# Attention on one Trainium2 core: the order of transposes, dense pieces and reads in a block of queries

## Chip, cores, metric

One core of one Trainium2 chip runs the kernel. The metric is the device time of one execution in microseconds (us); of several executions the median is taken.

## What is computed

One step of a hybrid encoder: a prompt of 1024 frames (with 16 meta tokens ahead of it) and 32 further frames of a running stream go through one input projection, a retention branch and an attention branch with forget gates, a merge and an MLP. All data are float32. The part that the change touches is the attention of one head:

```python
def fox_attend(q, k, v, cq, ck, allowed):
    s = jnp.einsum('bhqd,bhkd->bhqk', q.astype(jnp.float32), k.astype(jnp.float32)) * (FOX_DIM ** -0.5)
    s = s + cq[..., :, None] - ck[..., None, :]
    s = jnp.where(allowed, s, NEG_INF)
    p = jax.nn.softmax(s, axis=-1)
    return jnp.einsum('bhqk,bhkd->bhqd', p, v.astype(jnp.float32))
```

There are 8 heads of 128 channels, 8 blocks of 128 prompt queries and one block of 32 sample queries. Block j of the prompt sees 16 meta keys and the keys of blocks 0 to j; the sample block sees 512 cached keys and its own 32.

## The kernel before

Every engine has its own program, written out by hand, and semaphores tie them together; no scheduler moves anything. Dense products are kept near float32 accuracy by splitting both operands into a high and a low part and adding three products on TensorE (PE).

The eight heads of attention run one after the other (`for head in range(FH)` on PE, line 913). In between stand the dense products of other outputs (a retention input and two gates), cut into 27 pieces a head of 8 matmuls each (`piece`, whose matmuls are at L281). They fill PE while the softmax of a block is made elsewhere. For block j of a head the work goes like this:

- **PE, `scores`** (L870, for the sample block L873 and L874): scores of block j into PSUM.
- **VectorE (DVE), `maxes`** (L1483 to L1486): adds the decay and the mask, writes the sums to `prob` and takes the negative maximum of each row.
- **ScalarE (ACT), `exps`** (L1185): the exponential, with its row sum. Ahead of it in ACT's program stands ACT's share of the turned blocks (L1192), behind it for j = 2, 4, 6 a weight cast (`w_hi`, L263).
- **DVE, `scale_probs`** (L1491, L1492): reciprocal of the row sum, then the probabilities times it; it signals `probs_ready`.
- **PE, `turn_probs`** (L854, for the sample block L852): transposes the probabilities, up to eight blocks of keys, into the two banks of `ps_turn`; it waits for `probs_ready`.
- **DVE and ACT, `reads`** (L1499, L1192): copy the turned groups into `probsT`; groups of even number are DVE's, of odd number ACT's.
- **PE, `weigh`** (L901): probabilities times values into `ps_out`; it waits for the copies. Block 7 has a ninth block of keys, a third group, that is turned here.
- **DVE, `out_read`** (L1506): copies the result into `fox_stage`.

PE's program overlaps two blocks: scores of block j, a dense piece, transposes of block j-1, a dense piece, weighing of block j-1. DVE's step j is: multiplication of block j-1, maximum of block j, copies of the turned block j-1, reading of dense results (`turn_read`, L1522 to L1530) where one is due, reading of the result of block j-1, and in steps 2, 4 and 6 the low part of a weight unit (`w_lo`, L268, here called the split, which waits for ACT's cast). DVE and ACT run their programs strictly in order, and PE its matmuls too.

Of the kernel before, what the change touches and what calls it, by code (L numbers as in the profile page):

```python
# [51 lines left out]
def hybrid_step(nc, x_prompt, x_sample, state_ret, cache_k, cache_v, cache_logf, meta, norm1_g, w_in,  # L52
# [196 lines left out]
    def ring(u):  # L249

        return 1 + (u.first - U_TURN) % 3 if U_TURN <= u.first < U_GB else u.mod(4)
# [49 lines left out]
    def link(dve, ins, chain):  # L301

        ins.then_inc(dch, 1)
        chain[0] = chain[0] + 1
        dve.wait_ge(dch, chain[0].v)
# [90 lines left out]
    def step_groups(j):  # L396
        return [g for g in range(len(GROUPS)) if GROUPS[g][0] == j]
# [22 lines left out]
    def turned_at(j, b):  # L420

        return b if j == NT else (0 if b == NT else b + 1)
# [3 lines left out]
    def att_shape(j):  # L426

        return (slice(0, P), NM + P * (j + 1)) if j < NT else (S_ROWS, NPAST + NS)
# [371 lines left out]
    def _(pe):  # L800
# [41 lines left out]
        def tgroup(h, g):  # L842
            j, blocks, bank = GROUPS[g]
            pe.wait_ge(t_read[bank], h.times(PER_BANK[bank], T_READ0[bank] + nth(g)))
            if j < 0:
                for src, c, n in turn_prologue(blocks)[0]:
                    mm = nc.tensor.transpose(pt[:, bank, c:c + n], src, ident[0:n, 0:n])  # L847
            else:
                for x, b in enumerate(blocks):
                    p = prob[:, j % 2, prob_col(j, b):prob_col(j, b) + P]  # L850
                    if j == NT:
                        mm = nc.tensor.matmul(pt[:, bank, x * NS:x * NS + NS], p, ident[:, S_ROWS], start=True, stop=True)  # L852
                    else:
                        mm = nc.tensor.transpose(pt[:, bank, x * P:x * P + P], p, ident[:])  # L854
            mm.then_inc(t_done[bank], 1)

        def turned_before(h, g):

            for b in range(2):
                pe.wait_ge(t_read[b], h.times(PER_BANK[b], T_READ0[b] + sum(x[2] == b for x in GROUPS[:g])))  # L860

        def scores(h, j):
            pe.wait_ge(s_read, h.times(9, S0 + j))
            if j == 0:
                turned_before(h, 6)
            if j < NT:
                n = NM + P * (j + 1)
                for a in range(0, n, 512):
                    b = min(n, a + 512)
                    mm = nc.tensor.matmul(ps[:, a:b], qT[:, j * P:j * P + P], kT[:, a:b], start=True, stop=True)  # L870
            else:
                q = qT[:, TOUT - P:TOUT]
                nc.tensor.matmul(ps[:, 0:512], q, kcT[:], start=True, stop=True)  # L873
                mm = nc.tensor.matmul(ps[:, 512:512 + NS], q, kT[:, NKEY:NKEY + NS], start=True, stop=True)  # L874
            mm.then_inc(s_done, 1)

        def turn_probs(h, j):

            pe.wait_ge(p_done, h.times(9, j + 1))
            for g in step_groups(j)[:2]:  # L880
                tgroup(h, g)

        def weigh(h, j):

            gs = step_groups(j)
            for g in gs[2:]:
                tgroup(h, g)
            early = [b for g in gs[:2] for b in GROUPS[g][1]]
            turned_before(h, gs[:2][-1] + 1)
            if j == 0:  # L890
                pe.wait_ge(ld_v, h.times(64, 64))
            pe.wait_ge(o_read, h.times(9, O0 + j))
            w = NS if j == NT else P
            if j == NT:
                parts = [(b, vcrow[:, b, :]) for b in range(NC)] + [(NC, vsrow[:])]
            else:
                parts = [(NT, vmrow[:])] + [(b, vrow[:, b, :]) for b in range(j + 1)]
            for x, (b, v) in enumerate(parts):
                if b not in early and parts[x - 1][0] in early:
                    turned_before(h, gs[-1] + 1)  # L900
                mm = nc.tensor.matmul(po[:, 0:w], v, pT[:, turned_at(j, b), 0:w], start=(x == 0), stop=(x == len(parts) - 1))  # L901
            mm.then_inc(o_done, 1)

        def piece(h, p):

            x, j = p // 9, p // 3 % 3
            c, w = (T3 if x == 0 else O3)[j]
            u = At(U_TURN + 3 * h.first + x, 3 * h.step, h.i)
            if p % 9 == 0:
                pe.wait_ge(w_lo_s, (u + 1).v)  # L910
            turned_piece(pe, At(N_TURN + 9 * h.first + p // 3, 9 * h.step, h.i), ring(u), c, w, p % 3)

        for head in range(FH):
            h = At(head)
            pe.wait_ge(ld_qk, h.times(96, 96))
            for g in range(6):
                tgroup(h, g)
                piece(h, g)
            scores(h, 0)
            for p in range(6, 9):  # L920
                piece(h, p)
            for j in range(1, 9):
                scores(h, j)
                piece(h, 7 + 2 * j)
                turn_probs(h, j - 1)
                piece(h, 8 + 2 * j)
                weigh(h, j - 1)
            piece(h, 25)
            turn_probs(h, 8)
            piece(h, 26)  # L930
            weigh(h, 8)

# [418 lines left out]
    def _(dve):  # L1351
# [118 lines left out]
        def maxes(h, j):  # L1470
            m, n = att_shape(j)
            if j == 0:
                dve.wait_ge(ld_n, h.times(16, 16))
                blocks = [P, NT, P]
                nc.vector.tensor_tensor(ncm[:, 0:SEQ].rearrange("p (b w) -> p b w", w=P),
                                        ncr[:, NM:NKEY].rearrange("p (b w) -> p b w", w=P),
                                        maskf[:].unsqueeze(1).to_broadcast(blocks), ALU.add)
                link(dve, nc.vector.tensor_tensor(ncm[S_ROWS, SEQ:TOUT], ncr[S_ROWS, NKEY + NPAST:], maskf[S_ROWS, S_ROWS],
                                                  ALU.add), ch)
            dve.wait_ge(s_done, h.times(9, j + 1))  # L1480
            z = prob[m, j % 2, 0:n]
            k0, d, c = (0, n - P, P * j) if j < NT else (NKEY, NPAST, SEQ)
            nc.vector.tensor_tensor(z[:, 0:d], ps[m, 0:d], ncr[m, k0:k0 + d], ALU.add)  # L1483
            nc.vector.tensor_tensor(z[:, d:n], ps[m, d:n], ncm[m, c:c + n - d], ALU.add).then_inc(s_read, 1)
            dve.wait_ge(s_read, h.times(9, S0 + j + 1))
            nc.vector.tensor_reduce(mx[m, j % 2:j % 2 + 1], z, AX.X, ALU.max, negate=True).then_inc(m_done, 1)  # L1486

        def scale_probs(h, j):
            dve.wait_ge(e_done, h.times(9, E0 + j + 1))
            m, n = att_shape(j)  # L1490
            link(dve, nc.vector.reciprocal(linv[m, j % 2:j % 2 + 1], lsum[m, j % 2:j % 2 + 1]), ch)  # L1491
            nc.vector.tensor_scalar(prob[m, j % 2, 0:n], prob[m, j % 2, 0:n], linv[m, j % 2:j % 2 + 1], None,  # L1492
                                    ALU.mult).then_inc(p_done, 1)

        def reads(h, gs):
            for g in gs:
                if GROUPS[g][2] == 0:
                    dve.wait_ge(t_done[0], h.times(PER_BANK[0], T_ATT[0] + nth(g) + 1))
                    read_group(lambda o, i_: nc.vector.tensor_copy(o, i_), g).then_inc(t_read[0], 1)  # L1499
# [35 lines left out]
        with dve.Fori(0, FH // 2) as i:  # L1535
            for b in range(2):
                h = At(b, 2, i)
                ch[0] = At(c0.first + 10 * b, 20, i)
                reads(h, range(3))
                turn_read(h, 0)  # L1540
                reads(h, range(3, 6))
                maxes(h, 0)
                turn_read(h, 1)
                for j in range(1, 9):
                    scale_probs(h, j - 1)
                    maxes(h, j)
                    if j in (2, 5, 8):
                        turn_read(h, {2: 3, 5: 5, 8: 7}[j])
                    reads(h, step_groups(j - 1))
                    if j in (1, 3, 6):  # L1550
                        turn_read(h, {1: 2, 3: 4, 6: 6}[j])
                    out_read(h, j - 1)
                    if j in (2, 4, 6):
                        turn_split(h, {2: 2, 4: 3, 6: 4}[j])
                scale_probs(h, 8)
                reads(h, step_groups(8))
                turn_read(h, 8)
                out_read(h, 8)
# [322 lines left out]
```

## Time and profile before

| | |
|---|---|
| median of 3 runs | 2206.3 us (2205.48 to 2206.36) |
| profiled execution | 2208.06 us, span 2206.4 us |
| TensorE clock granted, mean | 0.997 |
| PE busy | 2159.9 us, 98% of the span |
| DVE, ACT busy | 1075.4 us (49%), 547.0 us (25%) |
| attention stage | about 470 to 986 us of the span |
| one head in the middle of the stage | 64.61 us |

The profiled execution lies 1.76 us above the median. PE's column in the profile counts an instruction as busy from its start to a modelled end, and matmuls overlap, so starts are read rather than busy time: two dense matmuls of 352 columns start about 0.16 us apart. "PEld" is the weight load of a matmul, which runs ahead of it.

### The profile page before, as it was taken

Reading aid. Unit: us, or ns where it says so; the run is one execution under the profiler, and the core shown is the slowest. Engines: PE = TensorE matmul, PEld = TensorE weight load, DVE = VectorE, ACT = ScalarE, POOL = GpSimd, SP = SyncE. Lnnn points to the kernel's source line nnn. Section 1 sums busy time; section 2 is a strip of 40 time slices with the busy share of each in tenths; the row PEclk is TensorE's granted clock in tenths of the full one; section 3 lists DMA queues with packets and bytes.
Section 4 is the critical chain, followed back from the end, with each engine's and each line's share of the span. In section 5 each row is a group of like instructions: output and inputs, shape, how many; then the busy total and the mean of one; then the engine's idle time right before and its main releaser. Section 6 shows DMA issues by size and latency. Waiting matters only on the chain.

```text
span 2206.4 us, 35785 instructions
## 1 busy us (share of the span) xinstructions
PE 2159.9 (98%) x14451; PEld 2095.5 (95%) x14451; DVE 1075.4 (49%) x2269; ACT 547.0 (25%) x1110; POOL 65.2 (3%) x116
## 2 busy tenths in 40 slices
PE   6999999999999999999999999989999999999998
PEld 6999999999888999989989999989999999999998
DVE  5444422246666666665565635474333333333333
ACT  4433200012222222231133323231212212122130
POOL 0000000000000000000000000000000000000000
PEclk9999999999999999999999999999999999999999
DMA  3322232423324432336435442111111111111111
GB/s 130 92 80 79 82 105 89 126 87 103 109 78 123 123 103 92 110 108 220 145 121 167 147 159 70 30 39 58 39 48 48 48 48 39 48 48 48 48 39 79
DMA packets 195035, 196.17 MB, mean 89 GB/s; under 512 B 9864, under 2 KB 173640, under 8 KB 194896
## 3 DMA queue, kind: packets, MB, share of 16 engines
q1 hardware_dynamic: 182096, 149.37, 22.5%
q0 software_dynamic: 12800, 44.72, 5.6%
q8 instruction: 114, 1.87, 0.3%
q14 instruction: 25, 0.20, 0.0%
HBM read 145.02 MB, written 49.04 MB: 88 GB/s over the span
## 4 chain that ended last, share of the span: by engine, by line
PE 93%; DVE 4%; issue 1%; ACT 1%; DMA 0%; SPq 0%; DVEq 0%; ACTq 0%
PE ps_mlp L281 36%; PE ps_dense L281 24%; PE ps_dense L297 18%; PE ps_out L901 4%; PE ps_scores L870 2%; PE ps_turn L854 2%; PE ps_scores L946 1%; PE ps_turn L847 1%; PE ps_scores L952 1%; PE ps_scores L951 1%; DVE w_lo L268 1%; DVE act_lo L336 0%; PE ps_turn L852 0%; PE ps_turn L322 0%; PE ps_turn L983 0%
## 5 line engine op out<-in xcount | busy, mean ns | idle before, releaser
L281 PE MATMUL ps_dense<-act_hi,w_lo 128*128 128x352 f32 (+2 forms) x1176 | 392.4, 334 | 0.5 <-DVE gated L1595 0.5
L281 PE MATMUL ps_dense<-act_hi,w_hi 128*128 128x352 f32 (+2 forms) x1176 | 391.6, 333 | 0.0
L281 PE MATMUL ps_dense<-act_lo,w_hi 128*128 128x352 f32 (+2 forms) x1176 | 391.2, 333 | 0.0
L297 PE MATMUL ps_dense<-w_lo,act_hi 128*128 128x256 f32 x1152 | 327.9, 285 | 0.7 <-DVE strip_rows L1377 0.7
L297 PE MATMUL ps_dense<-w_hi,act_lo 128*128 128x256 f32 x1152 | 327.2, 284 | 0.0
L297 PE MATMUL ps_dense<-w_hi,act_hi 128*128 128x256 f32 x1152 | 327.1, 284 | 0.0
L281 PE MATMUL ps_mlp<-act_hi,w_lo 128*128 128x352 f32 x960 | 311.0, 324 | 0.0
L281 PE MATMUL ps_mlp<-act_lo,w_hi 128*128 128x352 f32 x960 | 310.9, 324 | 0.0
L263 ACT CAST w_hi<-w_raw 128x1024 fp32r<-128x1024 f32 x153 | 157.5, 1042 | 617.2 <-PE ps_mlp L281 281.3
L281 PE MATMUL ps_mlp<-act_hi,w_hi 128*128 128x352 f32 x960 | 310.2, 323 | 0.0
L281 PE MATMUL ps_mlp<-u_hi,w_lo 128*128 128x352 f32 x768 | 248.0, 323 | 0.0
L281 PE MATMUL ps_mlp<-u_lo,w_hi 128*128 128x352 f32 x768 | 246.4, 321 | 0.0
L281 PE MATMUL ps_mlp<-u_hi,w_hi 128*128 128x352 f32 x768 | 246.2, 321 | 0.0
L281 PEld LDWEIGHTS ps_dense<-act_hi,w_hi 128*128 128x128 f32 x1176 | 221.7, 189 | 4.9 <-issue 1.6
L281 PEld LDWEIGHTS ps_dense<-act_lo,w_hi 128*128 128x128 f32 x1176 | 221.9, 189 | 3.6 <-issue 1.3
L281 PEld LDWEIGHTS ps_dense<-act_hi,w_lo 128*128 128x128 f32 x1176 | 221.7, 188 | 3.2 <-issue 0.8
L297 PEld LDWEIGHTS ps_dense<-w_lo,act_hi 128*128 128x128 f32 x1152 | 222.4, 193 | 0.9 <-DVE strip_rows L1377 0.9
L297 PEld LDWEIGHTS ps_dense<-w_hi,act_hi 128*128 128x128 f32 x1152 | 222.4, 193 | 0.0
L297 PEld LDWEIGHTS ps_dense<-w_hi,act_lo 128*128 128x128 f32 x1152 | 222.4, 193 | 0.0
L268 DVE TENSOR_TENSOR w_lo<-w_raw,w_hi 128x1024 fp32r<-128x1024 f32 x153 | 186.6, 1221 | 33.3 <-ACT w_hi L263 33.1
L1770 DVE TENSOR_TENSOR y_T<-y_T,ps_mlp 128x352 f32<-128x352 f32 x192 | 99.9, 520 | 205.5 <-PE ps_mlp L281 204.6
L1377 DVE COPY strip_rows<-ps_dense 128x256 f32<-128x256 f32 x144 | 61.1, 424 | 257.3 <-PE ps_dense L297 257.3
(209 smaller groups left out, 3000.2 us busy)
## 6 DMA issues: line engine op xcount, KB each, us to landing
w_raw<-in_w_in SPq DMA_DIRECT2D x65, 512.0 KB, 4.9
w_raw<-in_w_ff SPq DMA_DIRECT2D x64, 512.0 KB, 3.9
gates<-stage POOLq DMA_DIRECT2D x24, 528.0 KB, 3.4
stage<-gates SPq DMA_DIRECT2D x16, 528.0 KB, 3.7
out<-strip_rows POOLq DMA_DIRECT2D x8, 1024.0 KB, 5.4
negc_rows<-neg_cumsum SPq DMA_DIRECT2D x8, 792.0 KB, 6.6
rotated<-stage POOLq DMA_DIRECT2D x8, 536.0 KB, 3.0
fox_out_T<-fox_stage POOLq DMA_DIRECT2D x8, 528.0 KB, 4.9
```

What stands on the lines that cost most here:

```text
L263: nc.scalar.copy(wh[:, ring(u), :], raw[:, u.mod(2), :]).then_inc(w_hi_s, 1)
L268: nc.vector.tensor_tensor(wl[:, ring(u), :], raw[:, u.mod(2), :], wh[:, ring(u), :], ALU.subtract).then_inc(w_lo_s, 1)
L281: mm = nc.tensor.matmul(bank(n)[:, 0:w], lhs[:, k, m0:m0 + P], rhs[:, k, c:c + w], start=(x == 0), stop=(x == 3 * kc - 1))
L297: mm = nc.tensor.matmul(pd[:, n.mod(NB), 0:256], lhs[:, k, t], rhs, start=(k == 0 and q == 0), stop=(k == KC - 1 and q == 2))
L847: mm = nc.tensor.transpose(pt[:, bank, c:c + n], src, ident[0:n, 0:n])
L854: mm = nc.tensor.transpose(pt[:, bank, x * P:x * P + P], p, ident[:])
L870: mm = nc.tensor.matmul(ps[:, a:b], qT[:, j * P:j * P + P], kT[:, a:b], start=True, stop=True)
L901: mm = nc.tensor.matmul(po[:, 0:w], v, pT[:, turned_at(j, b), 0:w], start=(x == 0), stop=(x == len(parts) - 1))
L946: mm = nc.tensor.matmul(ps[:, 1024:1024 + RV], kd[0:m, c % 2, :], v, start=True, stop=True)
L951: nc.tensor.matmul(ps[0:m, 512:512 + RV], sTd[0:m, c % 2, 0:m], v, start=True, stop=False)
L1377: nc.vector.tensor_copy(rows[:, s.mod(2), i, :], pd[:, (n + i).mod(NB), 0:256]).then_inc(bank_free, 1)
L1770: nc.vector.tensor_tensor(y, y, bank(n)[:, 0:w], ALU.add).then_inc(bank_free, 1)
```

## The change

On PE the transposes of block j-1 go in front of the first of the two dense pieces, directly behind the scores of block j; at the end of a head they go directly behind the weighing of block 7. On DVE the copies of the first two turned groups go in front of the maximum of the next block; for block 7 the third group stays behind it.

```diff
             for j in range(1, 9):
                 scores(h, j)
+                turn_probs(h, j - 1)
                 piece(h, 7 + 2 * j)
-                turn_probs(h, j - 1)
                 piece(h, 8 + 2 * j)
                 weigh(h, j - 1)
+            turn_probs(h, 8)
             piece(h, 25)
-            turn_probs(h, 8)
             piece(h, 26)
             weigh(h, 8)
...
                 for j in range(1, 9):
                     scale_probs(h, j - 1)
+                    reads(h, step_groups(j - 1)[:2])
                     maxes(h, j)
                     if j in (2, 5, 8):
                         turn_read(h, {2: 3, 5: 5, 8: 7}[j])
-                    reads(h, step_groups(j - 1))
+                    reads(h, step_groups(j - 1)[2:])
                     if j in (1, 3, 6):
```

How the order of instructions moves, at three places. First PE, in a head's block 3: the scores of that block (L870, in two parts) and the transposes of block 2 (L854). Before:

```order
L870 MATMUL ps_scores<-fkT,fqT 128x512
L870 MATMUL ps_scores<-fkT,fqT 128x16
L281 MATMUL ps_dense<-act_hi,w_hi 128x352
L281 MATMUL ps_dense<-act_hi,w_lo 128x352
L281 MATMUL ps_dense<-act_lo,w_hi 128x352
L281 MATMUL ps_dense<-act_hi,w_hi 128x352
L281 MATMUL ps_dense<-act_hi,w_lo 128x352
L281 MATMUL ps_dense<-act_lo,w_hi 128x352
L281 MATMUL ps_dense<-act_hi,w_hi 128x352
L281 MATMUL ps_dense<-act_hi,w_lo 128x352
L854 MATMUL ps_turn<-ident,probs 128x128 x4
```

and now:

```order
L870 MATMUL ps_scores<-fkT,fqT 128x512
L870 MATMUL ps_scores<-fkT,fqT 128x16
L854 MATMUL ps_turn<-ident,probs 128x128 x4
L281 MATMUL ps_dense<-act_hi,w_hi 128x352
L281 MATMUL ps_dense<-act_hi,w_lo 128x352
```

The eight dense matmuls that stood between scores and transposes stand behind both; all sixteen of the block now come in one run.

Second PE, at the end of a head: the weighing of block 7 (L901) and the transposes of the sample block (L852). Before:

```order
L901 MATMUL ps_out<-probsT,fv_rows_m 128x128
L901 MATMUL ps_out<-probsT,fv_rows 128x128 x8
L281 MATMUL ps_dense<-act_hi,w_hi 128x352
L281 MATMUL ps_dense<-act_hi,w_lo 128x352
L281 MATMUL ps_dense<-act_lo,w_hi 128x352
L281 MATMUL ps_dense<-act_hi,w_hi 128x352
L281 MATMUL ps_dense<-act_hi,w_lo 128x352
L281 MATMUL ps_dense<-act_lo,w_hi 128x352
L281 MATMUL ps_dense<-act_hi,w_hi 128x352
L281 MATMUL ps_dense<-act_hi,w_lo 128x352
L852 MATMUL ps_turn<-ident,probs 128x32 x5
```

and now:

```order
L901 MATMUL ps_out<-probsT,fv_rows_m 128x128
L901 MATMUL ps_out<-probsT,fv_rows 128x128 x8
L852 MATMUL ps_turn<-ident,probs 128x32 x5
L281 MATMUL ps_dense<-act_hi,w_hi 128x352
L281 MATMUL ps_dense<-act_hi,w_lo 128x352
```

Nothing is left between the last product of block 7 and the transposes of the sample block.

Third DVE, step 6 of a head: the multiplication of block 5 (L1492), the sums and the maximum of block 6 (L1483 to L1486), the copy of DVE's turned group of block 5 (L1499). Before:

```order
L1492 TENSOR_SCALAR probs<-probs,row_sum_inv 128x784
L1483 TENSOR_TENSOR probs<-ps_scores,negc_rows 128x784
L1484 TENSOR_TENSOR probs<-ps_scores,negc_masked 128x128
L1485 REGISTER_ALU
L1486 TENSOR_REDUCE neg_max<-probs 128x1
L1498 REGISTER_ALU
L1499 COPY probsT<-ps_turn 128x384
```

and now:

```order
L1492 TENSOR_SCALAR probs<-probs,row_sum_inv 128x784
L1498 REGISTER_ALU
L1499 COPY probsT<-ps_turn 128x384
L1483 TENSOR_TENSOR probs<-ps_scores,negc_rows 128x784
L1484 TENSOR_TENSOR probs<-ps_scores,negc_masked 128x128
L1485 REGISTER_ALU
L1486 TENSOR_REDUCE neg_max<-probs 128x1
```

The copy moved from behind the maximum to directly behind the multiplication that it depends on by way of PE.

## Rows read from the trace of the kernel before

**Rows 1.** The page, part 1: busy us, share of span and instructions of each engine.

```profile
PE 2159.9 (98%) x14451; PEld 2095.5 (95%) x14451; DVE 1075.4 (49%) x2269; ACT 547.0 (25%) x1110; POOL 65.2 (3%) x116
```

**Rows 2.** Windows view, one head (the third of eight); PEclk, DMA share, GB/s close it.

```profile
597.89:662.50 64.61, 64.22 (x423) 58.87 (x423) 41.37 (x91) 15.81 (x31) 2.12 (x4) 1.00 0.36 105
```

**Rows 3.** Waits view, attention stage 478 to 986 us: total us, times, longest.

```profile
PEld ps_out L901 <- DVE probsT L1499: 10.0, 24, 0.6
...
PE ps_out L901 <- DVE probsT L1499: 2.8, 8, 0.4
```

**Rows 4.** Chain of waits in time order, same head, round block 0: start, us, what.

```profile
608.50 3.86 PE ps_dense L281 x24
...
612.82 1.29 PE ps_dense L281 x8
614.11 0.22 PE ps_turn L854 x2
614.32 1.28 PE ps_dense L281 x8
```

**Rows 5.** Timeline of PE, same head: start us, us, line, operation, out<-in, shape, count.

```profile
616.72 0.32 PE L281 MATMUL ps_dense<-act_hi,w_hi 128*128 128x352 f32 x1
...
621.36 0.32 PE L281 MATMUL ps_dense<-act_hi,w_lo 128*128 128x352 f32 x1
...
632.16 0.32 PE L281 MATMUL ps_dense<-act_hi,w_hi 128*128 128x352 f32 x1
...
638.88 0.32 PE L281 MATMUL ps_dense<-act_hi,w_lo 128*128 128x352 f32 x1
...
645.72 0.32 PE L281 MATMUL ps_dense<-act_lo,w_hi 128*128 128x352 f32 x1
...
652.31 0.32 PE L281 MATMUL ps_dense<-act_hi,w_hi 128*128 128x352 f32 x1
...
657.85 0.32 PE L281 MATMUL ps_dense<-act_hi,w_lo 128*128 128x352 f32 x1
...
658.97 1.29 PE L852 MATMUL ps_turn<-ident,probs 128*128 128x32 f32 x10
```

**Rows 6.** Timeline of DVE, same head: the multiplications at L1492, seven of nine.

```profile
617.17 0.36 DVE L1492 TENSOR_SCALAR probs<-probs,row_sum_inv 128x272 f32<-128x272 f32 x1
...
621.85 0.43 DVE L1492 TENSOR_SCALAR probs<-probs,row_sum_inv 128x400 f32<-128x400 f32 x1
...
632.41 0.56 DVE L1492 TENSOR_SCALAR probs<-probs,row_sum_inv 128x656 f32<-128x656 f32 x1
...
637.78 0.63 DVE L1492 TENSOR_SCALAR probs<-probs,row_sum_inv 128x784 f32<-128x784 f32 x1
...
645.34 0.69 DVE L1492 TENSOR_SCALAR probs<-probs,row_sum_inv 128x912 f32<-128x912 f32 x1
...
651.66 0.76 DVE L1492 TENSOR_SCALAR probs<-probs,row_sum_inv 128x1040 f32<-128x1040 f32 x1
...
658.40 0.50 DVE L1492 TENSOR_SCALAR probs<-probs,row_sum_inv 32x544 f32<-32x544 f32 x1
```

**Rows 7.** Timeline of DVE, same head: what stands round two of them; idle time in brackets.

```profile
614.36 0.42 DVE L1499 COPY probsT<-ps_turn 128x256 f32<-128x256 f32 x1 [0.53 <-PE ps_turn L854]
...
638.92 0.97 DVE L1483 TENSOR_TENSOR probs<-ps_scores,negc_rows 128x784 f32<-128x784 f32 x1 [0.51 <-PE ps_scores L870]
...
643.81 0.29 DVE L1506 COPY fox_stage<-ps_out 128x128 f32<-128x128 f32 x1 [1.04 <-PE ps_out L901]
...
644.02 1.22 DVE L268 TENSOR_TENSOR w_lo<-w_raw,w_hi 128x1024 fp32r<-128x1024 f32 x1
```

**Rows 8.** Timeline of ACT, same head: the weight cast for the third split.

```profile
642.32 1.03 ACT L263 CAST w_hi<-w_raw 128x1024 fp32r<-128x1024 f32 x1
```

**Rows 9.** Windows view, 102 to 108 us (columns as in rows 2).

```profile
102.00:108.00 6.00, 6.00 (x43) 5.98 (x41) 5.77 (x8) 2.26 (x5) 0.00 (x0) 0.72 0.01 3
```

**Rows 10.** Waits view, 99 to 103 us, PE alone.

```profile
PE ps_turn L829 <- DVE logf_T L1408: 2.5, 1, 2.5
```

## The prediction

> **What bounds the kernel now.** I read the engines' shares first, then the stage by windows, then PE's waits there, then the timelines of one head. PE is busy for 2159.9 of 2206.4 us and the next engine for half of that [rows 1], so time moves only where PE stands still or does other work. The change touches the attention stage alone: eight heads of some 64.6 us, in which PE shows 64.22 us busy of 64.61 and its clock is granted in full [rows 2]. What stands still there waits for one thing: the weighing waits for DVE's copy of the turned probabilities, 24 times, three in each head; weight loads wait 10.0 us in all, the matmuls themselves by their records 2.8 us [rows 3]. That is what the change can win. A weight load sits idle about one dense slot, 0.13 us, before the array is through with its work, and 10.0 - 24 x 0.13 = 6.9; I take 7 us, 0.87 a head, between ends of 2.8 and 10.0.
>
> **Part 1: the joined dense pieces.** No instruction is added or removed, on any engine; no DMA moves, and the stores and loads that wait for the results come at the same places in their queues. Does PE run dense matmuls faster in one run of sixteen than in two of eight? A run of 24 takes 3.86 us, 1.29 for eight; the eight behind scores take 1.29 and the eight behind transposes 1.28, with two transposes of 0.11 each between them [rows 4]. So breaking the run costs nothing, and joining it wins 0.00 us. The Trainium skill (Perfetto Trace Analysis, Matmul Optimizations) says that matmuls should execute back to back in batches, since the engine's power follows its use; by it the joined pieces would win something that it gives no figure for. The rows leave at most 0.01 us for each of 72 blocks, under 1 us.
>
> **Part 2: the copy ahead of the maximum.** The transposes leave a dense piece, 1.28 us, earlier, and the copies no longer stand behind the maximum, so copies are done long before the weighing asks for them, two dense pieces (2.57 us) later. The 0.87 us a head go: -0.87.
>
> **Part 3: the new wait.** The transposes need the multiplied probabilities. Before, a dense piece of 1.28 us lay between the scores and the transposes and covered the wait for them; that cover is gone. DVE can't send them earlier, because in its program the multiplication stands behind the reading of the previous result, which waits for the weighing directly ahead of the scores. In step 7, for instance, that reading starts at 643.81, the split at 644.02, the multiplication at 645.34 and lasts 0.69 [rows 6, 7]. So on PE the time from the weighing's end to the transposes is now filled by the scores alone. I work the wait out for each block as the end of the multiplication, plus 0.07 to PE (the last one ends at 658.90, its transposes start at 658.97), less the moment when PE has finished the scores, which is the start of the second dense matmul behind them less its own slot of 0.16 [rows 5, 6]:
>
> - Block 0: none, its multiplication is over long before.
> - Block 1: 617.17 + 0.36 + 0.07 = 617.60, against 616.72 - 0.16 = 616.56: 1.04. But DVE also gains here: it no longer idles 0.53 and copies for 0.42 behind the maximum [rows 7], and by my estimate starts the sums 0.55 later, behind the copy: 0.4 earlier in all. 0.64.
> - Block 2: 622.35 against 621.20: 1.15 (a split stands ahead of the multiplication).
> - Block 3: the two meet, 0.0 (the pattern of block 5, without its rows here).
> - Block 4: 633.04 against 632.00: 1.04 (split).
> - Block 5: 638.48 against 638.72: none.
> - Block 6: 646.10 against 645.56: 0.54 (split).
> - Block 7: 652.49 against 652.15: 0.34.
> - Sample block: 658.97 against 657.69: 1.28. Here no scores lie in between, only the weighing, whose result DVE reads first.
>
> Sum 4.99 us a head.
>
> **Part 4: what the copy ahead of the maximum delays.** DVE now stands in the copy until the turned block is there, and the maximum, the exponential and ACT's cast behind it come later. In step 6 PE is free for the transposes at 638.72; seven of 0.11, 0.2 to DVE and a copy of 0.45 bring the sums to about 640.14 instead of 638.92 [rows 5, 7], 1.2 later. The cast ended at 643.35 [rows 8] and now ends at about 644.6, while DVE wants its result at 644.02: the split, and with it block 6's probabilities, slip by some 0.65. For block 4 the same reckoning gives less, since the exponential there stood behind ACT's own copy before; I take 0.2, with ends of 0 and 0.65. Together 0.85. In block 2 there is no copy of DVE's. Block 7's third group and the sample block's exponential keep their places.
>
> Who waits behind PE's wait? The dense pieces, which then run without a gap; nothing overlaps them on PE, so every wait is a loss in full, and the next block starts from the new time. No store or load is late by it.
>
> **The sum.** A head gains 4.99 + 0.85 - 0.87 = 4.97 us, eight heads 39.8 us. Against the profiled execution, 2208.06, that is 2247.9; it stands 1.76 above the median of 2206.3, so the forecast is **2246.1 us**. Its ends: without the delay of part 4, and with 10.0 us won, 8 x 4.99 - 10 = +30, 2236; with 0.65 twice, all of block 1's 1.04, 0.1 more on each of six waits and 2.8 won, 8 x (4.99 + 1.3 + 0.4 + 0.6) - 2.8 = +55.5, 2262.
>
> **Rivals.**
> - *The clock falls.* At 99 us PE waits 2.5 us for DVE [rows 10], and from 102 to 108 us it is granted 0.72 of its clock [rows 9], between its levels of 2.4 and 1.2 GHz: 6 x 0.28 = 1.7 us lost. A head now has four waits over 1.1 us. If they cause a fall once a head, that is 8 x 1.7 = 13.6 more, 2260; at each of the four, 54 more, 2300. Against: none of the present waits, up to 0.6 us [rows 3], shows in the clock of a head [rows 2], and each new wait is about half of the one that did it. The Trainium skill (TensorE: Matmul & The Clock Gate, A second HAM failure mode) tells of a kernel in which short idle times between groups of matmuls did make the clock swing. Chance 0.08.
> - *DVE falls behind in all blocks.* With its stand in the copy the chain of DVE and ACT could end after the weighing in every wide block; then blocks 3, 5 and 7 wait 1.2 us too, 3.3 more a head: 2272. For it: DVE has little idle time left in step 6 (0.51 and 1.04 us [rows 7]); against, that 1.04 us is still more than the copy adds beyond part 4. Chance 0.07.
> - *Only the split blocks wait*, since elsewhere DVE comes in time: 1.15 + 1.24 + 1.19 - 0.87 = 2.7 a head, 2228. Against it stand the sample block's rows. Chance 0.06.
> - *Faster: the old waits go and no new ones come.* If PE's way through the scores were longer than DVE's way through reading, split and multiplication, 7 us would be won: 2199.3. It decides in favour of the change when the new waits of a head sum to under 0.87 us; the sample block alone has 1.28. Chance 0.03.
> - *Nothing that shows*: within 0.2%, about what a measurement of this kernel can tell from no change (4.4 us). New and old waits would have to cancel. Chance 0.02.
>
> **How the numbers follow.** The forecast's own mechanism has 0.74. Faster by over 0.2%: 0.03; within: 0.02; slower: 0.95. The range of 2230 to 2264 takes in the bounds of the sum (2236 to 2262), the clock falling once a head, and the edge of the smaller loss; left out are most of the other rivals, some 0.2.
>
> **What would show it.** In the profile after, the transposes at L854 and L852 wait for the multiplication at L1492: some 45 us in all, five or six of nine blocks a head, 1.1 to 1.3 us for the sample block; the wait of L901 for L1499 is gone; a head lasts about 69.6 us; dense pieces take 1.28 us as before; the clock stays full. DVE idles before L1499 for the transposes, and before the third split for the cast. A head of 64 us or less, or no wait at L852, would prove the reckoning wrong; a granted clock under 0.99 in the stage would speak for the first rival.

## The result and the profile after

The changed kernel takes 2254.94 us (median of 4 runs, 2252.37 to 2256.05) against 2206.33: ratio 1.0216, 95% interval 1.0204 to 1.0229. It is slower by 45 to 50 us. The forecast was +39.8 us and 2246.1. The profiled execution took 2254.56 us with a span of 2252.9, 46.5 us more than before.

The page after, part 1 (the columns of [rows 1]): the same number of instructions, and all engines busy for nearly the same time, PE for 9.5 us more.

```profile
PE 2169.4 (96%) x14451; PEld 2102.4 (93%) x14451; DVE 1077.1 (48%) x2269; ACT 548.7 (24%) x1110; POOL 65.2 (3%) x116
```

The waits view of the kernel after: weight loads first, then the matmuls of PE (total us, times, longest). The wait of L901 for L1499 [rows 3] is gone from the view; in its place the transposes wait for the multiplication.

```profile
PEld ps_turn L854 <- DVE probs L1492: 44.1, 52, 1.3
...
PEld ps_turn L852 <- DVE probs L1492: 10.4, 8, 1.3
...
PE ps_turn L854 <- DVE probs L1492: 29.9, 40, 1.1
...
PE ps_turn L852 <- DVE probs L1492: 8.9, 8, 1.1
```

The windows view after (columns as in [rows 2]): two heads that follow each other, then the ends of five heads.

```profile
608.82:678.28 69.46, 64.61 (x424) 58.99 (x423) 41.62 (x91) 16.03 (x31) 2.12 (x4) 1.00 0.33 97
678.28:749.47 71.19, 66.25 (x423) 60.33 (x423) 41.63 (x91) 17.31 (x32) 2.12 (x4) 0.98 0.32 95
...
600.00:610.00 10.00, 8.89 (x57) 8.70 (x57) 2.47 (x7) 1.77 (x3) 0.14 (x1) 0.83 0.00 0
740.00:750.00 10.00, 8.89 (x59) 8.70 (x59) 2.19 (x7) 2.38 (x4) 0.00 (x0) 0.83 0.01 2
810.00:820.00 10.00, 8.89 (x57) 8.68 (x56) 2.77 (x7) 1.10 (x3) 0.00 (x0) 0.83 0.00 0
950.00:960.00 10.00, 8.89 (x55) 8.68 (x54) 3.01 (x8) 1.10 (x3) 0.00 (x0) 0.83 0.01 2
1020.00:1030.00 10.00, 8.89 (x58) 8.68 (x57) 3.86 (x9) 2.38 (x4) 0.00 (x0) 0.89 0.00 0
1030.00:1040.00 10.00, 10.00 (x61) 9.29 (x61) 4.54 (x12) 2.33 (x2) 1.06 (x2) 0.94 0.27 110
```

Two things are to be seen. A head with its clock in full lasts 69.46 us; the forecast was 69.6. And in five of the eight heads the granted clock falls at the head's end (the last fall lies across the last two windows), which makes such a head about 1.6 us longer (1.5 to 1.7; 71.19 here). A head without such a fall is called undisturbed below, and falls are counted in the profiled execution of each kernel. So the time adds up: 8 x (69.46 - 64.61) = 38.8 us of new waits less the old ones, and 5 x 1.6 = 8.0 us of clock, 46.8 against the 46.5 between the two profiled executions.

Where the clock falls is plain in the timeline of PE after, here the end of the head ahead of 608.82 (start us, us, line, idle time in brackets). Dense matmuls start 0.16 us apart behind the transposes, and 0.30 apart further on. The windows view below it grants 0.50 of the clock there: 1.2 of 2.4 GHz.

```profile
602.45 1.30 PE L852 MATMUL ps_turn<-ident,probs 128*128 128x32 f32 x10 [1.11 <-DVE probs L1492]
...
603.99 0.32 PE L281 MATMUL ps_dense<-act_lo,w_hi 128*128 128x352 f32 x1
604.15 0.32 PE L281 MATMUL ps_dense<-act_hi,w_hi 128*128 128x352 f32 x1
...
606.15 0.49 PE L281 MATMUL ps_dense<-act_lo,w_hi 128*128 128x352 f32 x1
606.45 0.49 PE L281 MATMUL ps_dense<-act_hi,w_hi 128*128 128x352 f32 x1
```

```profile
605.00:607.00 2.00, 2.00 (x8) 2.00 (x8) 0.00 (x0) 0.00 (x0) 0.00 (x0) 0.50 0.00 0
```

The timeline of PE again, the undisturbed head from 608.82 on: all its waits of PE. They are those of blocks 1, 2, 4, 6, 7 and of the sample block, 4.84 us by their records.

```profile
628.14 0.55 PE L854 MATMUL ps_turn<-ident,probs 128*128 128x128 f32 x3 [0.46 <-DVE probs L1492]
633.95 0.66 PE L854 MATMUL ps_turn<-ident,probs 128*128 128x128 f32 x4 [1.06 <-DVE probs L1492]
645.68 0.87 PE L854 MATMUL ps_turn<-ident,probs 128*128 128x128 f32 x6 [0.89 <-DVE probs L1492]
659.79 1.09 PE L854 MATMUL ps_turn<-ident,probs 128*128 128x128 f32 x8 [1.07 <-DVE probs L1492]
666.59 1.09 PE L854 MATMUL ps_turn<-ident,probs 128*128 128x128 f32 x8 [0.25 <-DVE probs L1492]
673.47 1.30 PE L852 MATMUL ps_turn<-ident,probs 128*128 128x32 f32 x10 [1.11 <-DVE probs L1492]
```

The timeline of DVE round block 6's wait (659.79) shows why: the split waits for ACT's cast, and the multiplication stands behind it. Before, no idle time stood ahead of this split [rows 7].

```profile
656.91 0.29 DVE L1506 COPY fox_stage<-ps_out 128x128 f32<-128x128 f32 x1 [0.92 <-PE ps_out L901]
657.71 1.23 DVE L268 TENSOR_TENSOR w_lo<-w_raw,w_hi 128x1024 fp32r<-128x1024 f32 x1 [0.51 <-ACT w_hi L263]
659.04 0.69 DVE L1492 TENSOR_SCALAR probs<-probs,row_sum_inv 128x912 f32<-128x912 f32 x1
```

The chain of waits after, same head: the joined dense pieces.

```profile
628.68 2.54 PE ps_dense L281 x16
...
646.56 2.56 PE ps_dense L281 x16
```

Sixteen dense matmuls take 2.54 to 2.56 us, twice the 1.28 of [rows 4].

### The profile page after: what moved, and what is told of

It reads as the page before. It is cut to its first block, busy times and chain, and to the rows that moved or that the text cites. A ratio compares the mean times of both kernels' runs of the same rounds, so it can differ in the third digit from the quotient of the medians.

```text
span 2252.9 us, 35785 instructions
## 1 busy us (share of the span) xinstructions
PE 2169.4 (96%) x14451; PEld 2102.4 (93%) x14451; DVE 1077.1 (48%) x2269; ACT 548.7 (24%) x1110; POOL 65.2 (3%) x116
## 4 chain that ended last, share of the span: by engine, by line
PE 87%; DVE 7%; issue 3%; ACT 2%; DMA 0%; SPq 0%; ACTq 0%; DVEq 0%
PE ps_mlp L281 35%; PE ps_dense L281 22%; PE ps_dense L297 18%; PE ps_out L901 3%; PE ps_turn L854 2%; DVE probs L1492 1%; PE ps_scores L870 1%; ACT w_hi L263 1%; PE ps_turn L847 1%; PE ps_scores L946 1%; DVE neg_max L1486 1%; PE ps_scores L952 1%; PE ps_scores L951 1%; DVE probs L1483 1%; DVE w_lo L268 1%
```

## Experiments

Theory A is the forecast's: PE's transposes wait for the multiplication, because the reading of the result and the split stand ahead of it on DVE. Rival B puts the loss on the copies ahead of the maximum. A second question is what makes the clock fall. Times are compared with runs of the kernel before on the same chip (medians 2206.1 to 2207.9).

**The order of PE alone.** DVE as before.

```diff
-                    reads(h, step_groups(j - 1)[:2])
                     maxes(h, j)
...
-                    reads(h, step_groups(j - 1)[2:])
+                    reads(h, step_groups(j - 1))
```

> The new order of PE alone; DVE copies the turned block behind the maximum, as before. Theory A (PE's transposes wait for DVE's multiplication, which stands behind the split and the reading of the result in DVE's program; the copies ahead of the maximum only lengthen three of the waits): the waits of the sample block and of blocks 1, 2, 4, 6, 7 appear without the changed order of DVE, but shorter by about 1.3 us a head, since the cast is not late: +3.6 us a head, 8 x 3.6 = 29, about 2235 us, and up to 8 us more if the clock falls at the ends of heads as it does in the changed kernel. Rival B (the copies ahead of the maximum make the loss, by holding back the exponential and the cast): no change, 2206 us.

Measured: 2246.0 us, ratio 1.0177 (1.016 to 1.0194); three falls of the clock. Its windows view, an undisturbed head, and its timeline of PE, the waits of blocks 1 and 6:

```profile
606.35:675.09 68.74, 64.71 (x424) 59.02 (x423) 41.36 (x91) 16.04 (x31) 2.13 (x4) 1.00 0.33 98
```

```profile
625.44 0.55 PE L854 MATMUL ps_turn<-ident,probs 128*128 128x128 f32 x3 [0.26 <-DVE probs L1492]
...
656.50 1.09 PE L854 MATMUL ps_turn<-ident,probs 128*128 128x128 f32 x8 [0.47 <-DVE probs L1492]
```

Rival B falls as the whole cause: 4.13 us a head come from PE's order alone, 0.5 more than expected. The changed order of DVE adds the other 69.46 - 68.74 = 0.72, in blocks 6 (0.47 to 1.07) and 1 (0.26 to 0.46).

**The order of DVE alone.** PE as before.

```diff
-                turn_probs(h, j - 1)
                 piece(h, 7 + 2 * j)
+                turn_probs(h, j - 1)
...
-            turn_probs(h, 8)
             piece(h, 25)
+            turn_probs(h, 8)
```

> The new order of DVE alone; PE keeps a dense piece between scores and transposes. Theory A: the dense piece (1.28 us) covers the multiplication in the sample block and in block 2, while in blocks 1, 4, 6, 7 the multiplication comes later by the copies, so shorter waits show there: about +2.7 us a head, 2228 us, and no fall of the clock at the ends of heads. Rival B (the copies ahead of the maximum make the loss): nearly all of it, 2250 us or more.

Measured: 2223.21 us, ratio 1.0071 (1.0054 to 1.0088), no fall in the stage. A head takes 66.86 us, 2.25 more than before; I had expected 2.7 with a wait in block 7, which isn't there. Waits view:

```profile
PE ps_turn L854 <- DVE probs L1492: 18.8, 24, 1.0
```

So this half of the change costs time by itself as well: copies ahead of the maximum make DVE wait for PE, and blocks 1, 4 and 6 pay in spite of the dense piece. The two halves don't add (4.13 + 2.25 against 4.85 for both). The waits view of DVE, this run first and then the changed kernel, fits that: DVE stands less long in the copy when PE transposes early.

```profile
DVE probsT L1499 <- PE ps_turn L854: 75.3, 56, 2.6
...
DVE probsT L1499 <- PE ps_turn L854: 56.6, 56, 1.3
```

In the attention stage DVE's splits wait less for ACT's cast as well: 4.0 us in the changed kernel against 22.0 here.

**The sample block's transposes behind piece 25 again**, the rest as changed.

```diff
-            turn_probs(h, 8)
             piece(h, 25)
+            turn_probs(h, 8)
             piece(h, 26)
```

> The changed kernel, but the sample block's transposes stand behind piece 25 again. Theory A with the clock falling because of that one wait (it comes behind the weighing of block 7, at a head's end): the wait of 1.1 us a head goes, 9 us, and the falls of the clock, some 8 us more, go with it: about 2238 us, granted clock 1.00 at every head's end. Rival C (the clock falls because of all the waits in a head together): only the 9 us go, about 2246 us, and falls still show.

Measured: 2235.12 us, ratio 1.0128 (1.0111 to 1.0145). A head takes 68.1 to 68.4 us, and the whole stage has its clock, though 30 us of other waits stay. Waits view and windows view:

```profile
PE ps_turn L854 <- DVE probs L1492: 30.0, 40, 1.1
...
PE ps_turn L829 <- DVE logf_T L1408: 2.5, 1, 2.5
```

```profile
520.00:1036.00 516.00, 489.49 (x3197) 448.48 (x3197) 313.27 (x693) 125.65 (x232) 16.83 (x33) 1.00 0.33 101
...
102.00:108.00 6.00, 6.00 (x54) 5.98 (x55) 5.83 (x7) 2.24 (x4) 0.00 (x0) 1.00 0.01 3
```

The falls need the sample block's place; the five other waits of a head don't cause them. The last line shows something more: the wait of 2.5 us at 99 us is in this execution too, and here the clock stays full behind it, where [rows 9] show 0.72. So even the same wait at the same place doesn't always bring a fall.

**The splits in steps 4, 7 and 8**, the rest as changed.

```diff
+                    if j in (4, 7, 8):
+                        turn_split(h, {4: 2, 7: 3, 8: 4}[j])
                     out_read(h, j - 1)
-                    if j in (2, 4, 6):
-                        turn_split(h, {2: 2, 4: 3, 6: 4}[j])
```

> The changed kernel, but DVE's three splits stand ahead of the reading of the result in steps 4, 7 and 8, where DVE idles, and no longer ahead of the multiplications of blocks 2, 4 and 6. Theory A: the waits of the transposes in blocks 2, 4 and 6 go, about 3.5 to 3.75 us a head, 8 x that = 28 to 30, so about 2226 us; those of blocks 1, 7 and of the sample block stay, and with them the falls of the clock. Rival B (copies ahead of the maximum): the waits of blocks 4 and 6 stay, only block 2's goes (1.1 us a head), 2246 us.

Measured: 2228.01 us, ratio 1.0095 (1.0078 to 1.0112). An undisturbed head takes 65.96 us, 3.5 less, and the waits of blocks 2, 4 and 6 are gone. Three falls are left in the profiled execution, whose mean granted clock is 0.995; the three other executions show 0.991 to 0.993, so they lost more. Waits view:

```profile
PE ps_turn L852 <- DVE probs L1492: 8.9, 8, 1.1
...
PE ps_turn L854 <- DVE probs L1492: 6.7, 18, 0.6
```

**Both repairs together**, the edits of the last two runs.

> The changed kernel with both repairs, the splits in steps 4, 7 and 8 and the sample block's transposes behind piece 25. Theory A: the gains add up, 3.5 + 1.3 us of a head of 69.45, so 64.6 to 64.7 us, with no fall of the clock: about 2207 us, level with the kernel before; left are the waits of blocks 1 and 7 (0.7 us a head). If the clock fell because of the sum of all waits, or the repairs overlap: 2212 us or more.

Measured: 2207.61 us, ratio 1.0004 (0.9995 to 1.0014), a head of 64.70 us, no fall in the stage. The gains add up as the waits do.

**The multiplication of block j ahead of the reading of block j-1's result**, the rest as changed.

```diff
+                scale_probs(h, 0)
                 for j in range(1, 9):
-                    scale_probs(h, j - 1)
                     reads(h, step_groups(j - 1)[:2])
...
+                    scale_probs(h, j)
                     out_read(h, j - 1)
...
-                scale_probs(h, 8)
```

> The changed kernel, but DVE multiplies block j ahead of its reading of the result of block j-1 and of the split, so those two no longer stand between the copies and the multiplication. Theory A: what is left is a wait of about 0.45 us in block 1, 0.4 in block 7 and 0.1 in the sample block, and the old waits of the weighing are gone too: a head of 64.2 to 64.8 us against 69.45, no fall of the clock, 2204 to 2209 us. Rival B (the copies ahead of the maximum hold the chain back, wherever the reading and the split stand): the waits of blocks 4 and 6 stay for the most part, 2220 us or more. Rival D (a late reading of the result takes the place: the weighing waits for L1506): as much again appears at L901, 2220 us or more.

Measured: 2205.52 us, ratio 0.9994 (0.9985 to 1.0004), a head of 64.28 us. The copies ahead of the maximum are still there; once the reading of the result and the split no longer stand between them and the next multiplication, the transposes' waits at L854 shrink to 3.0 us in the whole kernel (waits view), and no wait at L901 takes their place:

```profile
PE ps_turn L854 <- DVE probs L1492: 3.0, 10, 0.6
```

**The same with the order of PE alone** (DVE's copies behind the maximum).

> The new order of PE alone, with the multiplication of block j ahead of DVE's reading of the result of block j-1. Theory A: 0.2 us of wait left in block 1 and 0.1 in the sample block: a head of about 63.9 us, 2201 us, no fall of the clock. If the joined dense pieces are worth something by themselves (the prediction's part 1 says nothing), it is below the kernel before with its splits moved; if theory A is wrong and PE's order itself costs, it stays at 2235 us or above.

Measured: 2200.74 us, ratio 0.9971 (0.9959 to 0.9983), a head of 63.76 us. PE's new order is harmless where DVE multiplies first. The two edits together win 0.85 us a head on the kernel before; no run has DVE's early multiplication with PE's old order, so which of the two wins it is open.

**The kernel before with the splits in steps 4, 7 and 8** (the edit shown above, nothing else).

> The kernel before, PE's and DVE's order unchanged, but DVE's three splits stand ahead of the reading of the result in steps 4, 7 and 8. Theory A: the waits of the weighing for DVE's copies in blocks 2, 4 and 6 (0.87 us a head by the prediction's own count) were behind the splits as well and go: a head of about 63.7 us, 2199 to 2201 us, faster than both kernels. Rival E (something else, a transfer or the dense results, holds a head at 64.6 us): no change, 2207 us.

Measured: 2196.47 us (5 runs), ratio 0.9953 (0.9939 to 0.9966), faster than both kernels. Windows view, one head:

```profile
595.01:658.50 63.49, 63.49 (x423) 58.94 (x423) 41.80 (x91) 15.72 (x31) 2.13 (x4) 1.00 0.36 107
```

PE is busy for all of it: this is a head without any wait. The old waits were thus worth 64.61 - 63.49 = 1.12 us a head. Set beside the joined pieces of the run before (63.76), from one block's scores to the next block's, six of eight blocks agree within 0.02 us. One is 0.07 shorter joined, and one is 0.33 longer, where a wait of the weight loads (0.69) is left ahead of block 1's transposes. So where neither order waits, joining wins at most 0.1 us a head.

**The clock: one wait alone, at two places.** First only the sample block's transposes ahead of piece 25, all else as before; then only block 2's transposes ahead of the dense piece.

```diff
+            turn_probs(h, 8)
             piece(h, 25)
-            turn_probs(h, 8)
```

> The kernel before with one edit: the sample block's transposes stand ahead of piece 25, so that the wait behind the weighing of block 7 is the only new one. Theory A with the clock falling because of that one wait: a head of about 65.8 us (+1.15), and on top falls of the clock at the ends of some heads, 1.65 us each, 3 to 5 of 8 as in the changed kernel: 2206.5 + 9 + 5 to 8, about 2221 to 2224 us. Rival C (the falls need the other waits of the head too): 2216 us, granted clock 1.00 throughout the stage.

Measured: 2224.16 us, ratio 1.0079 (1.0062 to 1.0096), falls in four of eight heads. Heads take 65.9 us, or 67.5 with a fall. Waits view, then one of the falls in the windows view:

```profile
PE ps_turn L852 <- DVE probs L1492: 8.9, 8, 1.1
```

```profile
730.00:740.00 10.00, 10.00 (x61) 9.95 (x61) 2.42 (x5) 0.59 (x1) 0.53 (x1) 0.83 0.36 114
```

```diff
+                if j == 3:
+                    turn_probs(h, j - 1)
                 piece(h, 7 + 2 * j)
-                turn_probs(h, j - 1)
+                if j != 3:
+                    turn_probs(h, j - 1)
```

> The kernel before with one edit: block 2's transposes alone stand ahead of the dense piece. A wait of about the same length as the sample block's (1.1 to 1.3 us), in the middle of a head, and the old wait of block 2's weighing (0.32) goes: about +0.95 us a head, 2214 us. If any wait of that length makes the clock fall, falls show here as well and it is 2219 us or more; if the place at the head's end, behind the weighing of block 7 and ahead of the sample block's narrow transposes, is what matters, the clock stays at 1.00 in the stage.

Measured: 2214.96 us, ratio 1.0038 (1.0024 to 1.0052). The wait is as long (1.1 us by the records, eight times; the line numbers of this kernel are 3 higher), and the clock of the stage stays full. Waits view and windows view:

```profile
PE ps_turn L854 <- DVE probs L1495: 8.5, 8, 1.1
```

```profile
520.00:1036.00 516.00, 505.54 (x3299) 464.60 (x3298) 320.48 (x725) 126.71 (x234) 17.37 (x34) 1.00 0.37 112
```

So a wait of that length isn't enough. What is particular to the head's end: behind that wait come the sample block's ten transposes, into 32 columns each, and ahead of it stands the weighing of block 7 in place of scores.

**The same wait at the head's end, with dense matmuls behind it.**

```diff
+            pe.wait_ge(p_done, h.times(9, 9))
             piece(h, 25)
             turn_probs(h, 8)
```

> The kernel before with one wait put in on PE: for the sample block's multiplication, ahead of piece 25; the transposes stay behind the piece. The wait is as long and at the same place as in the run with the sample block's transposes moved (1.1 us behind the weighing of block 7), but wide dense matmuls follow it, not the narrow transposes. If the wait alone makes the clock fall: the same again, a head of 65.9 us, 3 to 5 falls of 1.6 us, 2221 to 2225 us. If the narrow transposes directly behind the wait are needed: no fall, granted clock 1.00 in the stage, 2216 to 2218 us.

Measured: 2217.54 us, ratio 1.0049 (1.0032 to 1.0066), and no fall in any head. Waits view (line numbers 1 higher) and windows view:

```profile
PE ps_dense L281 <- DVE probs L1493: 8.9, 8, 1.1
```

```profile
520.00:1036.00 516.00, 504.05 (x3279) 462.57 (x3280) 318.31 (x720) 125.82 (x233) 17.41 (x34) 1.00 0.36 112
```

The wait is the same, 8.9 us in eight times, at the same place; only what follows it differs. The weighing stands ahead of the wait here too. Wait and narrow transposes in one stretch bring the falls; each without the other doesn't, as this run and the kernel before show. Whether the weighing ahead of them is needed as well, no run shows.

## Why the prediction was right, and where not

- **Direction and mechanism: right.** The cover of 1.28 us was needed, and PE's transposes wait for DVE's multiplication in the six blocks that were named.
- **Part 1, the joined pieces, 0.00: right.** 2.54 us for sixteen, and where neither order waits its blocks take the same time within 0.07 us. The Trainium skill (Perfetto Trace Analysis, Matmul Optimizations) wants matmuls back to back in batches; here pieces of eight with transposes between them lose nothing that shows.
- **Part 2, the old waits, 0.87: low.** A head without them is 1.12 shorter, 9.0 us in all, near the upper end that was given (10.0). The deduction of 0.13 for each wait was too large: from scores to scores, blocks 2, 4 and 6 of the kernel before are 0.25, 0.62 and 0.29 longer than in the kernel before with its splits moved, where their weight loads wait 0.29, 0.65 and 0.32.
- **Part 3 with part 4, the new waits, 5.84: right in sum.** Against the head without waits they cost 69.46 - 63.49 = 5.97; the records show 4.84 of it as idle time, about 0.2 less for each of the six. Within the sum one step was wrong: for block 1 the copy ahead of the maximum was to shorten the wait, from 1.04 to 0.64. With PE's order alone the record shows 0.26, and the copy makes it 0.46. The transposes come earlier already, and that alone takes DVE's idle time away. That the term still came near, 0.46 and some 0.2 unrecorded against 0.64, is luck. The changed order of DVE, 0.85 in part 4, measured 0.72: by the records mostly block 6 (0.60), as worked out, and block 1 (0.20); block 4, for which 0.2 was taken, has 0.02.
- **The clock: the step that failed.** The sum counted it at nothing; as a rival it had 0.08, once a head or at each of four waits. It came in 5 of 8 heads and behind one kind of wait: 8.0 us, about what the forecast lacked (38.8 measured for the waits against 39.8). The sign that was named for it came: 0.98 is granted from 466 to 1032 us, the stage after. The price, 1.7 us a fall, was right; the argument against it failed, that each wait is only half of the one that did it at 99 us [rows 9, 10]. That wait itself has no fall behind it where the sample block's transposes stand behind piece 25 again. The length of a wait was not the measure: 1.06 us ahead of block 2's transposes did nothing, 1.11 us ahead of the sample block's did. The Trainium skill (TensorE: Matmul & The Clock Gate, A second HAM failure mode) tells of short idle times that make the clock swing; the changed kernel agrees in part, at 1.11 us. With the sample block's transposes behind piece 25 five waits of up to 1.07 us a head left the clock full, and the last two runs add that it depends on what stands beside the wait.

Open: why three to five heads of eight show a fall, and others, with the same wait of 1.11 us, don't; and whether other sparse work in place of these transposes does the same.

## What to carry to other kernels

Before moving a piece of work out from between a producer and its consumer, look at what stands ahead of the producing instruction in its own engine's program: here it was the weight split and a read of an earlier result, and moving the splits two or three steps on won 10 us where the change lost 48. Filler work between two dependent steps is worth its place as long as the producer comes late, even if joined filler looks tidier. A new wait on a saturated TensorE also has to be priced by its neighbours: here small transposes directly behind it brought falls of the clock, and wide matmuls there didn't.

## What the runs showed of the hardware unexpectedly

- The granted clock went to half at the ends of heads behind an idle time of 1.11 us followed by ten transposes into 32 columns, and not behind the same idle time followed by dense matmuls of 352 columns. One fall costs 1.5 to 1.7 us.
- The fall comes late: PE resumes at 602.45, its dense matmuls still start 0.16 us apart at 604.15, and 0.30 apart at 606.15.
- A program without a single wait in a head (63.49 us busy of 63.49) shows what the waits of a head stood for that [rows 3] records before as 2.8 / 8 = 0.35 us on PE and 10.0 / 8 = 1.25 us on its weight loads: 1.12 us. The weight loads' rows were the better guide there. In the changed kernel the cost, 5.97, lies between the two: 4.84 by PE's records, and (44.1 + 10.4) / 8 = 6.8 by those of its weight loads.
